# Expert blocks in two halves of 32 tokens, turned by VectorE, with weight tiles loaded in rows of 8 KB

### What does this kernel compute?

```python
def moe_ffn(x, router_w, router_b, w_gate, w_up, w_down):
    ...                                  # group, two experts of it, and weights wts for each token
    order = jnp.argsort(flat_e)          # the 1280 (token, expert) slots, by expert
    ...                                  # each expert's slots padded to whole blocks
    def expert_block(args):
        xe, e = args
        return (jax.nn.silu(xe @ w_gate[e]) * (xe @ w_up[e])) @ w_down[e]
    yb = lax.map(expert_block, (xb.reshape(n_blocks, MOE_BLOCK, dm), blk_expert)).reshape(-1, dm)
    y_slot = yb[dest] * wts.reshape(-1)[order][:, None].astype(x.dtype)
    return jax.ops.segment_sum(y_slot, tok, num_segments=n_tok)
```

### What was edited?

A block is now two halves of 32 tokens. In SBUF the 1024 columns of a half lie as four groups of 256 columns on the four groups of 32 partitions, so that a VectorE transpose of 32 x 32 squares turns the block; the weights' rows are reordered on the host to match. TensorE's transposes and ScalarE's copies go. For a half, gate and up are one product of 2 x 256 columns a column group, with four column groups of 32 tokens; all eight tile pairs are gone through for half 0 and then for half 1, and `gu_done` counts in half 1 alone. Down goes likewise, half by half, except in the last two blocks, where both halves are the 64 columns of one product. Gate and up tiles are loaded as one pair of 1 MB (rows of 8 KB), down tiles two by two; the ten staged tiles stay single. The transposes for the last two blocks' tokens move in between the two blocks.

```diff
...
+SUB = MB // 2
+Q = 4
+QC = D // Q
...
+GU_PLACE = (0, 1, 9, 5, 6, 7, 8, 2)
+DN_PLACE = (3, 4, 10, 11)
...
-        w_slot = [at(f"expert_w{s}", end - s * 4096, [P, KD, P]) for s in range(3 * KF)]
-        x_blk = at("x_block", qs0, [P, 512])
-        x_blk_t = at("x_block_t", qs0 + 2048, [P, KD, MB])
-        act_t = at("act_t", qs0 + 4096, [P, KF, MB])
-        y_blk = at("y_block", qs0 + 6144, [P, 512])
-        silu = at("silu_tmp", qs0 + 8192, [P, 2, 256])
-        acts = at("activations", qs0 + 10240, [P, 2, 256])
+        w_gu_sb = [at(f"expert_gu{k}", end + 4096 - (u + 1) * 8192, [P, 2, D]) for k, u in enumerate(GU_PLACE)]
+        w_dn_sb = [at(f"expert_dn{m}", end + 4096 - (u + 1) * 8192, [P, 2, D]) for m, u in enumerate(DN_PLACE)]
+        x_blk = at("x_block", qs0, [P, 2, QC])
+        x_blk_t = at("x_block_t", qs0 + 2048, [P, 2, KD, SUB])
+        act_t = at("act_t", qs0 + 4096, [P, KF, 2, SUB])
+        y_blk = at("y_block", qs0 + 6144, [P, 2, QC])
+        silu = at("silu_tmp", qs0 + 8192, [P, 2, QC])
...
             def load_staged(e, s):
-                sp.dma_start(stage[s], (w_gate, w_up)[s % 2][bass.ds(e, 1), s // 2, :, :, :]
-                             .rearrange("a p k c -> p (a k c)")).then_inc(stage_in[s], 16)
+                sp.dma_start(stage[s], w_gu[bass.ds(e, 1), s // 2, :, s % 2, :]
+                             .rearrange("a p c -> p (a c)")).then_inc(stage_in[s], 16)
 
             def load_rest(b, e, staged):
                 sp.wait_ge(gu_done, b * KF + (staged // 2 + 1))
...
                     if f > staged // 2:
                         sp.wait_ge(gu_done, b * KF + (f + 1))
-                    sp.dma_start(w_slot[3 * f][:, :, :], w_gate[bass.ds(e, 1), f, :, :, :]
-                                 .rearrange("a p k c -> p (a k) c")).then_inc(gu_in[f], 16)
-                    sp.dma_start(w_slot[3 * f + 1][:, :, :], w_up[bass.ds(e, 1), f, :, :, :]
-                                 .rearrange("a p k c -> p (a k) c")).then_inc(gu_in[f], 16)
+                    sp.dma_start(w_gu_sb[f][:, :, :].rearrange("p w c -> p (w c)"), w_gu[bass.ds(e, 1), f, :, :, :]
+                                 .rearrange("a p w c -> p (a w c)")).then_inc(gu_in[f], 16)
                 if staged == 0:
                     for f in range(STAGED // 2):
-                        sp.wait_ge(gu_in[f], 64)
+                        sp.wait_ge(gu_in[f], 32)
                         sp.sem_inc(slot_filled, 2)
-                for f in range(KF):
-
-                    sp.wait_ge(down_done, b * KF + (f + 1))
-                    sp.dma_start(w_slot[3 * f + 2][:, :, :], w_down[bass.ds(e, 1), f, :, :, :]
-                                 .rearrange("a p k c -> p (a k) c")).then_inc(dn_in[f], 16)
+                for m in range(DN):
+                    sp.wait_ge(down_done, b * KF + (2 * m + 2))
+                    sp.dma_start(w_dn_sb[m][:, :, :].rearrange("p j c -> p (j c)"), w_dn[bass.ds(e, 1), m, :, :, :]
+                                 .rearrange("a p j c -> p (a j c)")).then_inc(dn_in[m], 16)
 
...
-                    nc.gpsimd.tensor_copy(w_slot[3 * f + s % 2][:, :, :].rearrange("p k c -> p (k c)"), stage[s])\
+                    nc.gpsimd.tensor_copy(w_gu_sb[f][:, s % 2, :], stage[s])\
...
+            def take_gates(h):
+                nc.scalar.activation(silu[:, h, :], ps[:, h, QC:2 * QC], ACT.Silu).then_inc(silu_ready, 1)
             def load_x(row):
-                for g in range(2):
-                    act.dma_start(x_blk[MB * g:MB * g + MB, :], x_sorted[bass.ds(row, MB), 512 * g:512 * g + 512])\
+                for h in range(2):
+                    act.dma_start(x_blk[:, h, :], x_sorted[bass.ds(row + SUB * h, SUB), :].rearrange("t (q c) -> q t c", q=Q))\
                         .then_inc(x_blk_in, 16)
...
+                    act.wait_ge(half_done, i + 1)
+                    take_gates(0)
+                    act.wait_ge(gu_done, i * KF + KF)
+                    take_gates(1)
+                    act.wait_ge(xt_copied, i + 2)
                     load_x(i * MB + 2 * MB)
                     act.wait_ge(y_copied, i + 2)
...
+            dve.wait_ge(picked0, 1)
+            vec.transpose(x_blk_t[:, :, :, :].rearrange("p h k t -> p (h k t)"), ps[:, 5, :]).then_inc(xt_copied, 1)
...
+            def take_prod(h):
+                vec.tensor_tensor(acts[:, h, :], silu[:, h, :], ps[:, h, 0:QC], ALU.mult).then_inc(prod_ready, 1)
+
+            def turn_act(h):
+                vec.transpose(act_t[:, :, h, :], acts[:, h, :].rearrange("p (j l) -> p j l", l=SUB)).then_inc(act_ready, 1)
+
+            def turn_x():
+                vec.transpose(x_blk_t[:, :, :, :].rearrange("p h k t -> p (h k t)"),
+                              x_blk[:, :, :].rearrange("p h c -> p (h c)")).then_inc(xt_copied, 1)
+
...
+                    for h in range(2):
+                        dve.wait_ge(silu_ready, i * 2 + (h + 1))
+                        take_prod(h)
+                        dve.wait_ge(prod_ready, i * 2 + (h + 1))
+                        turn_act(h)
+                    dve.wait_ge(x_blk_in, i * 32 + 32)
+                    turn_x()
...
-            def gates(s):
-                half, kp = s // 4, s % 4
-                for k2 in range(2):
-                    for w in range(2):
-                        rows = w_slot[3 * s + w][:, :, :].rearrange("p k c -> p (k c)")
-                        for g in range(2):
-                            at_col = 512 * k2 + 256 * g
-                            last = mm(ps[MB * g:MB * g + MB, 2 * half + w, 0:256], x_blk_t[:, 2 * kp + k2, :],
-                                      rows[:, at_col:at_col + 256], start=(kp == 0 and k2 == 0), stop=(kp == 3 and k2 == 1))
-                last.then_inc(gu_done, 1)
-
-            def turn_act(a):
-                for j in range(2):
-                    last = nc.tensor.transpose(ps[:, 5 + 2 * a, j * P:(j + 1) * P], acts[:, a, j * P:(j + 1) * P], ident)
-                last.then_inc(act_turned, 1)
-
-            def down(f):
+            def gates(h, k):
+                for g in range(Q):
+                    last = mm(ps[SUB * g:SUB * g + SUB, h, :].rearrange("p (w c) -> p w c", w=2), x_blk_t[:, h, k, :],
+                              w_gu_sb[k][:, :, QC * g:QC * g + QC], start=(k == 0), stop=(k == KD - 1))
+                if h == 1:
+                    last.then_inc(gu_done, 1)
+                elif k == KD - 1:
+                    last.then_inc(half_done, 1)
+
+            def down(h, j):
+                for g in range(Q):
+                    last = mm(ps[SUB * g:SUB * g + SUB, 4, QC * h:QC * h + QC], act_t[:, j, h, :],
+                              w_dn_sb[j // 2][:, j % 2, QC * g:QC * g + QC],
+                              start=(j == 0), stop=(j == KF - 1))
+                if h == 1:
+                    last.then_inc(down_done, 1)
+
+            def down_both(j):
                 for half in range(2):
-                    last = mm(ps[MB * half:MB * half + MB, 4, :], act_t[:, 4 * (f // 4) + 2 * (f % 2) + f // 2 % 2, :],
-                              w_slot[3 * f + 2][:, 4 * half:4 * half + 4, :].rearrange("p k c -> p (k c)"),
-                              start=(f == 0), stop=(f == KF - 1))
+                    last = mm(ps[MB * half:MB * half + MB, 4, :], act_t[:, j, :, :].rearrange("p h t -> p (h t)"),
+                              w_dn_sb[j // 2][:, j % 2, 512 * half:512 * half + 512],
+                              start=(j == 0), stop=(j == KF - 1))
                 last.then_inc(down_done, 1)
 
...
+            def wait_gates(e, k):
+                if k < STAGED // 2:
+                    pe.wait_ge(slot_filled, e * STAGED + (2 * k + 2))
+                else:
+                    pe.wait_ge(gu_in[k], e * 16 + 16)
+
             with pe.Fori(1, NBLK) as i:
+                with pe.If(i < last2):
                     e = pe.value_load(rint[0:1, bass.ds(i, 1)], min_val=0, max_val=EXPERTS - 1)
                     pe.wait_ge(xt_copied, i + 1)
+                    for k in range(KD):
+                        wait_gates(e, k)
+                        gates(0, k)
+                    for k in range(KD):
+                        gates(1, k)
+                    pe.wait_ge(act_ready, i * 2 + 1)
+                    pe.wait_ge(y_copied, i + 1)
+                    for j in range(KF):
+                        if j % 2 == 0:
+                            pe.wait_ge(dn_in[j // 2], e * 16 + 16)
+                        down(0, j)
+                    pe.wait_ge(act_ready, i * 2 + 2)
+                    for j in range(KF):
+                        down(1, j)
                 pe.nop()
 
+            for u in range(2):
+                e = pe.value_load(rint[0:1, bass.ds(last2 + u, 1)], min_val=0, max_val=EXPERTS - 1)
+                pe.wait_ge(xt_copied, last2 + (u + 1))
+                for k in range(KD):
+                    wait_gates(e, k)
+                    gates(0, k)
+                for k in range(KD):
```

(127 more changed lines are left out.)

100 lines of the change are left out of this document (15 added, 85 removed).

### What does the profiler show before the change?

How to read it: one execution, slowest core, us unless ns; L and a number is a source line. 1 busy time by engine, 2 the same in 40 slices (tenths; PEclk the granted TensorE clock), 3 DMA queues, 4 the chain that set the end, 5 groups by cost and what they waited for, 6 DMA issues and landing times.

```text
span 1436.8 us, 25808 instructions
## 1 busy us (share of the span) xinstructions
PE 1337.9 (93%) x10155; PEld 837.8 (58%) x10156; DVE 414.1 (29%) x886; ACT 263.3 (18%) x401; POOL 235.1 (16%) x285
## 2 busy tenths in 40 slices
PE   5899999977999999999958999999999999999975
PEld 3688778756676677764434455555555555454532
DVE  4692870375622210113362000000000000000065
ACT  3305002243125000001111111111111111111102
POOL 0033403200000000000023022012022222223310
PEclk9899999998999999999979999999999999999997
DMA  7459632345430412514088619819949999999993
GB/s 303 150 130 391 149 71 68 80 148 194 148 131 3 177 44 78 215 39 167 15 336 343 257 44 383 340 29 350 393 151 398 379 403 381 404 379 397 383 401 122
DMA packets 92365, 322.30 MB, mean 224 GB/s; under 512 B 12000, under 2 KB 12384, under 8 KB 91536
## 3 DMA queue, kind: packets, MB, share of 16 engines
q1 hardware_dynamic: 72304, 268.77, 49.5%
q0 software_dynamic: 11216, 38.41, 8.7%
q10 hardware_dynamic: 8784, 14.24, 3.2%
HBM read 286.18 MB, written 33.10 MB: 222 GB/s over the span
## 4 chain that ended last, share of the span: by engine, by line
PE 72%; DMA 13%; DVE 5%; issue 3%; SPq 3%; ACT 2%; POOL 0%; POOLq 0%; DVEq 0%; ACTq 0%
PE ps L2236 18%; PE ps L1771 11%; PE ps L2247 10%; PE ps L1759 9%; DMA expert_w<-in_w_down 9%; PE ps L2150 5%; PE ps L2199 5%; SPq L557 3%; PE ps L1863 2%; PE ps L1946 2%; DMA expert_w<-in_w_up 2%; PE ps L2242 1%; DMA x_sorted<-h,router_ints 1%; PE ps L1832 1%; PE ps L2226 1%
## 5 line engine op out<-in xcount | busy, mean ns | idle before, releaser
L2236 PE MATMUL ps<-expert_w,x_block_t 128*64 128x256 f32 x3584 | 403.8, 382 | 15.1 <-issue 6.5
L2236 PEld LDWEIGHTS ps<-expert_w,x_block_t 128*64 128x64 f32 x3584 | 256.0, 137 | 163.1 <-issue 31.5
L2247 PE MATMUL ps<-expert_w,act_t 128*64 128x512 f32 x896 | 213.9, 604 | 3.6 <-DMA expert_w<-in_w_down 2.6
L1771 PE MATMUL ps<-h_t,weight_ring 128*128 128x320 f32 x640 | 178.4, 435 | 0.0
L1771 PEld LDWEIGHTS ps<-h_t,weight_ring 128*128 128x128 f32 x640 | 121.5, 191 | 50.9 <-issue 2.8
L1759 PE MATMUL ps<-h_t,weight_ring 128*128 128x320 f32 x512 | 145.4, 447 | 2.8 <-ACT h_t L749 2.8
L1669 DVE TENSOR_TENSOR activations<-silu_tmp,ps 128x256 f32<-128x256 f32 x56 | 23.6, 421 | 375.9 <-ACT silu_tmp L967 375.9
L1759 PEld LDWEIGHTS ps<-h_t,weight_ring 128*128 128x128 f32 x512 | 100.1, 197 | 45.2 <-issue 6.9
L2247 PEld LDWEIGHTS ps<-expert_w,act_t 128*64 128x64 f32 x896 | 57.8, 136 | 103.1 <-issue 78.2
L692 POOL COPY expert_w<-staged 128x1024 f32<-128x1024 f32 x42 | 43.9, 1044 | 414.5 <-PE ps L2236 269.0
L1690 DVE COPY y_block<-ps 128x512 f32<-128x512 f32 x25 | 17.3, 692 | 188.7 <-PE ps L2247 188.7
(11 more groups left out here) (362 smaller groups left out, 1224.2 us busy)
## 6 DMA issues: line engine op xcount, KB each, us to landing
expert_w<-in_w_down SPq DMA_DIRECT2D x128, 512.0 KB, 13.2
weight_ring<-in_stream SPq DMA_DIRECT2D x98, 512.0 KB, 4.9
expert_w<-in_w_gate SPq DMA_DIRECT2D x58, 512.0 KB, 11.8
expert_w<-in_w_up SPq DMA_DIRECT2D x58, 512.0 KB, 12.8
staged<-in_w_gate SPq DMA_DIRECT2D x28, 512.0 KB, 14.0
gathered<-in_w_gate SPq DMA_DIRECT2D x28, 512.0 KB, 16.0
gathered<-in_w_up SPq DMA_DIRECT2D x28, 512.0 KB, 16.5
x_sorted<-zero POOLq DMA_DIRECT2D x18, 512.0 KB, 13.8
```

Of the source, the lines that this page charges most:

```text
L1771: last = mm(pair(job)[:, a, :], w[:, k, :], h_t[:, k, a * HALF:(a + 1) * HALF], start=(k == 0), stop=(k == KD - 1))
L2236: last = mm(ps[MB * g:MB * g + MB, 2 * half + w, 0:256], x_blk_t[:, 2 * kp + k2, :], rows[:, at_col:at_col + 256], start=(kp == 0 and k2 = ...
L2247: last = mm(ps[MB * half:MB * half + MB, 4, :], act_t[:, 4 * (f // 4) + 2 * (f % 2) + f // 2 % 2, :], w_slot[3 * f + 2][:, 4 * half:4 * ha ...
```

### How fast was the old version?

| | |
|---|---|
| time, median of three runs | 1444.61 us (1433.77 to 1446.91) |
| the profiled execution: its own time, its span | 1438.59 us, 1436.8 us |
| TensorE products busy | 1337.9 us (93% of the span), 10155 instructions |
| TensorE weight loads busy | 837.8 us (58%) |
| VectorE, ScalarE, GpSimd busy | 414.1, 263.3, 235.1 us |
| the chain that ended last | TensorE 72%, DMA 13%, VectorE 5% |
| the gate and up tiles, the down tiles in that chain | products 18% and 10%; DMA of the down tiles 9% |
| DMA | 322.30 MB, mean 224 GB/s; 379 to 404 GB/s in seven of the last ten slices of the span |

### What was predicted before the run?

The prediction took TensorE to bound the kernel from first block to last, with DMA full too after 1100 us. 44 us saved, less 28 and 4 us of waits, gave 12 us gained: 1432 us, between 1400 and 1474.

### What happened to the run time?

The kernel now needs 4.8% more time.

The changed kernel takes 1510.57 us (median; 1506.15 to 1517.37) where the kernel before takes 1443.09 in the same comparison: the ratio is 1.0482, with a 95% interval of 1.0416 to 1.0548. The change made the kernel slower by 4.8%. The profiled execution of the changed kernel took 1512.48 us, its span is 1510.6 us (before: 1436.8), and its mean granted TensorE clock 0.926 (before: 0.969).

The account below looks back on a forecast made before the run.

Parts of the forecast that it names:

- TensorE's work: All 28 blocks: transposes go, 44.2 us in all, products keep their columns; a block costs 22 us instead of 23.6.
- The rival it named: Gates: four groups of 32 overlap worse than two of 64; 6 ns a pass, 43 us, time 1475; chance 0.23.
- VectorE's turns: VectorE, busy 3.5 us of 50, hides turns: half 0 under half 1's gates, half 1 under down's first half.
- 4 us of new wait: Seven places where a one-block expert precedes another: tiles wanted earlier, freed later; 28 us, plus 4 at the last expert.
- The larger loads: Weight loads: 8 KB rows may lift the DMA rate; no row prices them, counted as nothing.
- The gain: TensorE's saving from removing the transposes, 44 us, less 28 and 4 us of waits: 12 us gained.

Follow-up runs that it names:

- run 128: Not a follow-up run: "run" is a verb here; in the changed kernel four column groups of 32 run 128 passes of 512 columns in 13.94 us.

### Why was the prediction wrong?

The forecast was 12 us gained; 67 were lost.

**TensorE's work: right.** The prediction took the transposes out, left the products at their columns, and so had a block cost some 1.6 us less. Measured from start to start, a block that waits for nothing takes 20.9 us, where blocks before took 22.5. The rival it named, that four column groups of 32 overlap worse than two of 64, didn't happen: 128 passes of 512 columns take 13.94 us, 109 ns each, where two groups had needed 113 ns for half the columns. VectorE's turns were hidden, too: from the third block to the last two TensorE waits for none of them.

**Where the loss falls: right. Its size and its cause: wrong.** The prediction had 4 us of new wait at each place where an expert of one block is followed by another, because half 0 of the gates wants the tiles earlier and frees them later. In the changed kernel there are six such stretches in the 24 blocks from the third to the 26th, and each loses 17.5 us to its full-speed time, 104.9 us in all; in the kernel before, the same reckoning gives 1.2 us each. With the rows transferred another way (below) and the gates' order kept, a stretch still loses 9.1 us. So two steps failed: half of the loss has a cause that the prediction didn't name, and the 4 us for what it did name were about half of what stayed. That the gates' order is the reason for what stayed is not shown. With the gates and the down products put back in the order of before, and the output rows stored as before, a stretch lost 7.5 us, but blocks took 22.4 us again and the kernel 1486.7 (1484.0 with the loads put back too); with half 1 of the gates only two tile pairs behind half 0 it took 1531.0, longer than the change.

**The main cause: a term the sum didn't have.** The prediction never priced the transfers of a block's own rows. A block's input rows come in, and its output rows go out, as two transfers each that the change arranged with four as their outermost dimension (the four column groups). By the trace they ran on a quarter of DMA, and held up the weight tiles there. From 1147.1 to 1166.1 us of the changed kernel SyncE asks for no tile, and yet from 1154 on DMA's share stands at 0.26 with about 100 GB/s for 12 us. The DMA queues of 1154 to 1162 us (packets, MB, share of the 16 engines) say what it is:

```profile
q1 hardware_dynamic: 180, 0.66, 20.0%
q10 hardware_dynamic: 179, 0.18, 6.2%
```

The first queue is that of the weight tiles, the second that of the block's rows. So most of it is what is left of the last staged tiles, which land 19.2 to 22.1 us after they were asked for. In the packet records of the trace four to six packets are under way at a time all through these 12 us, where a full stretch has 14 and more: tiles that were spread over all engines wait for the last four. From 800 to 1400 us there are 120 us with four to six packets under way in the changed kernel and 3 in the kernel before; 60 with both orders put back and the output rows stored as before, so that only the input rows are in transfers of four; and 7 with the rows spread.

VectorE waits 144.5 us in all for the previous block's store. The same bytes in the same rows, arranged over 32 partitions for each transfer and with nothing else touched, bring the kernel from 1510.6 to **1455.6 us**, let the share fall to 0.07 there, and leave none of that wait. That is 55 us, against the 67 by which the change is slower; in ratios to the kernel before, 1.0138 in place of 1.0482. The 24 blocks take 557.0 us instead of 607.3, where the kernel before took 546.3.

The Trainium skill, on its page "DMA: Bandwidth & Descriptors" in the section "Why a DMA increments its semaphore by 16 and not by 1", says that the number of engines a transfer runs on is the largest up to 16 that divides the slowest dimension on both sides, and its section "Rules for kernel authors" warns that an outermost dimension below 16 confines the whole transfer to at most that many engines. The trace agrees: a share of 0.26 with an outermost dimension of 4, and 55 us back with one of 32.

Why 256 KB in and out of a block are so dear: an estimate fits the picture of four engines that are behind. The queue of these rows had 13872 packets in 2.7% of 16 x 1510.6 us, 47 ns each. A block's 512 rows (64 in and 64 out, in four pieces each) are thus some 24 us of engine time: 6 us on each of four engines, or 1.5 on each of sixteen. For three blocks and two experts, 2 x 12.6 MB at 400 GB/s are 63 us, and 3 x 6 us make 81; the trace has 81.5 us (1153.62 to 1235.09). With the rows spread it would be 63 + 4.5 = 67.5, and it has 71.75. The trace doesn't say which engine moved a packet; that the same four carry the rows and are behind with the weights is inferred from the queues, the packets under way and these sums.

**How a stall grows.** The prediction counted waiting alone. In a stall, where groups of 8 passes alternate with waits of 1 to 2 us, the granted clock is 0.50 of full speed (1121 to 1123 us), and 8 passes take 1.94 us instead of 1.06. This adds 57 us to the gates' passes, beside 93.8 us of idle time before them.

**The larger loads: counted as nothing, and not nothing.** With 512 KB tiles in 4 KB rows instead, the changed kernel took 1534.6 us: in this order the 8 KB rows are worth 24 us. With both orders put back they are worth none (1484.0 without them, 1486.7 with).

**The gain was counted in full, and went into the slow stretches.** The prediction let TensorE keep all it saves beside 4 us a place. But with the transfers spread the two stretches of five blocks took 114.0 and 113.8 us, against 114.0 and 113.4 before: three blocks at 20.9 us, and two that take some 51 together where they took some 46. In one such pair 20.5 MB were moved (50.82 us at 403 GB/s), before 18.2 MB (45.80 us at 397 GB/s). The kernel before moves 379 to 404 GB/s in nine of the last ten slices of its span, where the table of its profile says seven. DMA is full in both, with shares of 1.02 and 1.03; after the change less had been brought in ahead of the pair, and faster blocks then only waited longer.

**What stays open.** With the spread transfers the kernel is still 1.4% slower than before, and three blocks with two experts take 71.75 us instead of 68.5. Both move 26.7 MB in that time. But with the rows spread nothing at all is under way for 4.2 us of each such period (1134.7 to 1138.9 us, for one), while SyncE waits for the gates to free a tile; the kernel before has no such pause after 1065 us. That is enough for the difference and points to tiles freed late. Yet moving half 1 of the gates up to two pairs behind half 0 gave nothing there (1458.3 us): TensorE then waited 20.2 us for down tiles, and the pause stayed at 3.9 us or more. On the kernel before, tiles wanted twice as early and freed in the last half alone did cost 65 us (1500.7 us). How much of the last 1.4% is this order isn't settled; the rows spread together with both orders put back were not run.

### What carries over to other kernels?

When tiles are cut anew, look at the outermost dimension of every transfer that carries them, the small ones too: here one that has only four there took a quarter of DMA, and the big loads beside it waited for that quarter. In the trace, look for a DMA share that stands still at a fraction such as 0.26 where no new load is asked for, ask whose queue it is, and look for a wait on a small store; all of it was visible before any experiment. Where the traffic is full, an order of products that was faster on TensorE bought nothing here: compare the tiles' time from landing to release, too.

### What did the runs show that was not expected?

- Four column groups of 32 run 128 passes of 512 columns in 13.94 us and 128 of 256 columns in 7.1: 109 and 55 ns a pass. Nothing is lost against two groups of 64.
- Two times 256 KB for each block, carried by a quarter of DMA, cost a program that moves 322 MB some 55 us.
- Where waits of 1 to 2 us stood between groups of 8 passes, the granted clock was 0.50; the 72 passes behind such a stall took 10.32 us, where full speed would be 7.8.
- The order of tiles alone, with no product changed, cost the kernel before 65 us, with nothing under way on DMA for 7 to 9 us in each period from 1100 us on, where that kernel itself has no such pause.
